# Values first from row-halved weight tiles, with 24 products of ones ahead of them, in a hybrid-attention layer on 8 cores

## The chip, the cores and the metric

The kernel runs on 8 cores of one Trainium2 chip (two dies of four cores). Each core has a matrix engine, TensorE (PE in the profile, its weight loads PEld), and VectorE (DVE), ScalarE (ACT), GpSimd (POOL) and SyncE (SP) beside it. The metric is the device time of one execution in microseconds (us), that of the slowest core.

## What is computed

One layer with two attention branches, for a prompt of 1024 rows and 64 new sample rows with a cache of 2048 rows, all float32. Around the change only its first part matters, the norm and the input projections:

```python
def rmsnorm(x, g):
    return x * rsqrt(mean(x * x, axis=-1) + EPS) * g

h = rmsnorm(x, g_mix)                      # x: rows x 1024
z = h @ w_in + b_in                        # 1024 columns of h to qa, ka, va, qb, kb, vb, fl, ga, gb
...
lf = log_sigmoid(fl)                       # forget gates, 8 heads
ya = sink_attention(qa, ka, va, ...)       # window attention, 2 key heads
yb = fox_attend(qb, kb, vb, cumsum(lf))    # full attention with forgetting
x = x + (sigmoid(ga) * (ya @ w_oa) + sigmoid(gb) * (yb @ w_ob)) @ w_out
y = rmsnorm(x + ffn(rmsnorm(x, g_ffn)), g_final)
```

Each core owns 128 prompt rows and 8 sample rows (136 rows, "own"), but it needs keys and values of all 1088 rows and computes them itself: no core talks to another.

## The kernel before

The program is written engine by engine, with counting semaphores between them; nothing schedules it but the order in which each engine's block is written.

**Weights.** All weights come as chunks of 128x1024 float32 (512 KB) in the order of the list `CHUNKS` (two chunks of queries, four of values `vb`, seven tiles `x` of the other cores' prompt rows, six more of queries, three of gates, `ka`, `va`, `kb`, ...). SyncE fetches them into `w_raw`, at first a ring of 5 slots: before it issues chunk i it waits until the chunk that held the slot is done with (`raw_free`). The own rows `x_first` come through ScalarE's queue, the parameters `par` (with the norm's weights g_mix) through SyncE's ahead of the chunks.

**Two accuracies.** Queries, gates and all later weights are multiplied in plain float32 (`own_block`, L554): 8 products of 128x128 weights with the own rows, 136 wide. Values and keys are computed for all rows in three float32r products instead (`three`, L541 to L543): both operands are split in a rounded high part and the rest, `w_hi`/`w_lo` and `h_hi`/`h_lo`. ScalarE makes the high part of a chunk (`split_hi`, L894), DVE the low one (`split_lo`, L1175).

**Norm.** The rows are multiplied by g_mix only. The factor 1/rms comes in when results are taken from PSUM. For each tile of rows x (in the order `ORDER`: own rows, sample rows, then seven prompt tiles) ScalarE squares (`square`), DVE adds 8 parts in three additions (`summed`, L1182 to L1189), TensorE multiplies the sums by ones (`statistics`, L577), ScalarE takes the root (`token_root`, L949), DVE inverts it (`token_inverse`). A prompt tile is scaled by g_mix on GpSimd (L488) once it has been squared; then ScalarE makes h_hi (`high`, L943) and DVE h_lo (`low`, L1196). DVE's `prepared(x)` is `summed(x)` and `low(x)`.

**Start of the program.** TensorE multiplies query blocks 0 and 1 with the own rows as they come (`h_own`, scaled by DVE in eight operations, L1241), spreads the own sums over all partitions (L596), then runs the value blocks: `value_block(c, x)` for column half c (the first 264 columns wide, with the 8 forget columns, the second 256) and tile x: (0,0), statistics(1), (0,1), (1,0), (1,1), and then for each prompt tile x = 2 to 8 (0,x), statistics(x), (1,x). Values rotate through PSUM banks 4 to 7; a block may start once DVE has taken the one four before it (`values_taken`, L1220 and L1222). A `vb` chunk holds 128 columns for all 1024 rows of the weight, so block (0, .) needs the first two chunks whole. Query blocks 0 and 1 are scaled by DVE into `q_tmp` (L1210), since `h_own` is multiplied by 1/rms only afterwards (L1259). After the values come queries 2 to 7, gates 0 to 2, the rows of 1/rms (L626), and the key blocks from `ka` on. ScalarE takes each query from PSUM in three operations (L906, L911) and each gate in one (L916), and splits `ka`, `va` and `kb` among them.

The 24 products, the order on ScalarE and DVE in this start, and the blocks from the first query to `ka` are the places of the change.

Of the kernel before, what the change touches and what calls it, by code (L numbers as in the profile page):

```python
# [59 lines left out]
Q_FIRST = 2  # L60
QUERY = [("qb", j) for j in range(4)] + [("qa", j) for j in range(4)]
CHUNKS = QUERY[:Q_FIRST] + [("vb", j) for j in range(4)] + [("x", t) for t in range(7)] + QUERY[Q_FIRST:]
# [39 lines left out]
for _j in range(Q_FIRST):  # L102
    DENSE.append((("q", _j), _j, "dve"))
# [4 lines left out]
for _j in range(Q_FIRST, 8):  # L108
    DENSE.append((("q", _j), _j % 3, "act"))
# [97 lines left out]
def build_program():  # L207
# [33 lines left out]
    with ExitStack() as ctx:  # L241
# [74 lines left out]
        q_tmp = place("q_tmp", [P, 4, OWN], at=V0)  # L316
# [104 lines left out]
        def half_of(t, i):  # L421
            name = CHUNKS[i]
            if name[0] == "vb":
                at, n = V_COLS[name[1] // 2]
                return t[:, at:at + KD * n].rearrange("p (k n) -> p k n", k=KD)[:, :, P * (name[1] % 2):P * (name[1] % 2) + P]
            at = 1024 * (SPLIT_INDEX[i] % PARTS)
            return t[:, at:at + 1024].rearrange("p (k n) -> p k n", k=KD)

# [18 lines left out]
        def _(sp):  # L447
            sp.dma_start(par[:, :], par_d).then_inc(par_landed, 16)
# [25 lines left out]
        def _(g):  # L474
            g.wait_ge(*landed_at(CH["qb", 0]))
            g.dma_start(wf_raw[:, :, :], wf_d.rearrange("p (k h) -> p k h", k=KD)).then_inc(wf_landed, 16)
            g.wait_ge(*landed_at(CH["vb", 1]))
# [5 lines left out]
            for t in range(7):  # L483
                tile = k8(w_raw, RAW_SLOT[CH["x", t]])
                g.wait_ge(squared, t + 3)
                if t == 0:
                    g.wait_ge(par_landed, 16)
# [41 lines left out]
        def _(pe):  # L529
# [49 lines left out]
            def value_block(c, x):  # L579
# [6 lines left out]
                for k in range(KD):  # L586
                    last = three(ps[0:w, DENSE[n][1], 0:V_COLS[c][1]], h_hi[:, k, c0:c0 + w], h_lo[:, k, c0:c0 + w], hi[:, k, :], lo[:, k, :], k == 0, k == KD - 1)
# [3 lines left out]
            def query_block(i, ready=None):  # L591
                own_block(GROUP_AT["q", i], CH[QUERY[i]], h_own, ready=ready)
# [12 lines left out]
            value_block(0, 1)  # L605
            parts_ready(CH["vb", 3])
            value_block(1, 0)
# [7 lines left out]
            for i in range(Q_FIRST, 8):  # L615
                query_block(i)
# [31 lines left out]
            def window_scores(u):  # L648
                b = 2 * u
                if u == 0:  # L650
                    pe.wait_ge(q_taken, Q_FIRST)
# [234 lines left out]
        def _(a):  # L886
            def split_hi(i):
# [6 lines left out]
                nc.scalar.copy(half_of(w_hi, i), k8(w_raw, RAW_SLOT[i])).then_inc(hi_done, 1)  # L894
# [100 lines left out]
            for i in range(2, 7):  # L995
                queries(i)
# [708 lines left out]
```

## Time and profile before

| | us |
|---|---|
| median of 3 runs | 390.91 (389.94 to 392.77) |
| the profiled execution's own time | 391.21 |
| its span on the slowest core, 3 | 389.6 |
| spans of the 8 cores | 384.1 to 389.6 |

The profile is that of one execution on all cores. A span is the time from a core's first instruction to its last; the execution's own time holds the launch around it too. A timeline row gives the start, the duration, the engine and line, what is written from what, and in brackets how long the engine idled before it and what released it. A TensorE product in float32 counts as two records.

### The profile page before, as it was taken

To read this page: it belongs to the slowest core of one execution; us is meant where nothing else is said; L and a number is where in the kernel's file an instruction comes from. 1 tells how busy PE (TensorE), PEld (TensorE's weight loads), DVE (VectorE), ACT (ScalarE), POOL (GpSimd) and SP (SyncE) were. 2 spreads that over 40 slices of the span, in tenths; PEclk is the share of its full clock that TensorE was granted. 3 is DMA by queue.
4 is the path that set the end of the run, shared out by engine and by line. 5 is a ranking of instruction groups with operands and counts; after the bars stand their busy time and mean duration, and the time that the engine had idled before them with its cause. 6 is when DMAs were issued, how large, how long until landed. Compare 5 with 4: busy or idle time off the path is not lost.

```text
span 389.6 us, 8230 instructions; the slowest of 8 cores (384.1 to 389.6 us)
## 1 busy us (share of the span) xinstructions
PE 365.8 (94%) x3085; PEld 349.3 (90%) x3085; DVE 164.4 (42%) x346; ACT 104.6 (27%) x223; POOL 32.2 (8%) x45
## 2 busy tenths in 40 slices
PE   1699999997999999999989999999999999999993
PEld 1599999997999999877768889999999999999992
DVE  6499989603317896425461214323222122111113
ACT  3464331136312336435444140113000000110000
POOL 0134250000100000710000000010000000000000
PEclk9989999998999999999999999999999999999997
DMA  7883237075500000799996399999999999998101
GB/s 206 294 216 115 80 101 230 6 243 183 218 0 2 0 3 1 196 342 284 317 343 220 111 262 328 329 344 341 290 325 293 283 291 277 285 286 282 59 2 58
DMA packets 22039, 78.33 MB, mean 201 GB/s; under 512 B 2856, under 2 KB 2984, under 8 KB 21864
## 3 DMA queue, kind: packets, MB, share of 16 engines
q1 hardware_dynamic: 20736, 73.91, 60.6%
q0 software_dynamic: 1120, 3.34, 3.0%
q8 instruction: 26, 0.43, 0.4%
q10 hardware_dynamic: 144, 0.56, 0.4%
q14 instruction: 13, 0.11, 0.1%
HBM read 76.18 MB, written 1.61 MB: 200 GB/s over the span
## 4 chain that ended last, share of the span: by engine, by line
PE 89%; DMA 4%; issue 2%; DVE 2%; ACT 1%; SPq 0%; DVEq 0%; ACTq 0%
PE ps L554 37%; PE ps L879 10%; PE ps L541 10%; PE ps L543 9%; PE ps L542 9%; DMA w_raw<-weights 4%; PE ps L700 2%; PE ps L669 2%; PE ps L728 2%; PE ps L776 1%; PE ps L835 1%; PE ps L722 1%; PE ps L626 1%; PE ps L816 0%; PE ps L657 0%
## 5 line engine op out<-in xcount | busy, mean ns | idle before, releaser
L554 PE MATMUL ps<-h,w_raw 128*128 128x136 f32 x704 | 81.9, 279 | 0.0
L554 PEld LDWEIGHTS ps<-h,w_raw 128*128 128x128 f32 x704 | 81.7, 190 | 0.0
L554 PE MATMUL ps<-h_own,w_raw 128*128 128x136 f32 x384 | 51.5, 294 | 11.0 <-DMA w_raw<-weights 8.2
L554 PEld LDWEIGHTS ps<-h_own,w_raw 128*128 128x128 f32 x384 | 49.2, 203 | 12.5 <-issue 12.3
L541 PE MATMUL ps<-w_hi,h_hi 128*128 128x264 f32 (+3 forms) x144 | 42.2, 293 | 3.4 <-DVE w_lo L1252 3.4
L543 PE MATMUL ps<-w_hi,h_lo 128*128 128x264 f32 (+3 forms) x144 | 41.4, 288 | 0.0
L542 PE MATMUL ps<-w_lo,h_hi 128*128 128x264 f32 (+3 forms) x144 | 41.3, 287 | 0.0
L879 PE MATMUL ps<-act,w_raw 128*128 128x136 f32 x352 | 40.9, 279 | 0.0
L879 PEld LDWEIGHTS ps<-act,w_raw 128*128 128x128 f32 x352 | 40.8, 190 | 0.0
L541 PE MATMUL ps<-h_hi,w_hi 128*128 128x384 f32 (+1 forms) x112 | 36.8, 328 | 0.0
L542 PE MATMUL ps<-h_lo,w_hi 128*128 128x384 f32 (+1 forms) x112 | 36.5, 326 | 0.0
L543 PE MATMUL ps<-h_hi,w_lo 128*128 128x384 f32 (+1 forms) x112 | 36.5, 326 | 0.0
L541 PEld LDWEIGHTS ps<-w_hi,h_hi 128*128 128x128 f32 (+1 forms) x144 | 26.9, 187 | 3.7 <-issue 3.7
L542 PEld LDWEIGHTS ps<-w_lo,h_hi 128*128 128x128 f32 (+1 forms) x144 | 27.0, 187 | 0.0
L543 PEld LDWEIGHTS ps<-w_hi,h_lo 128*128 128x128 f32 (+1 forms) x144 | 26.9, 187 | 0.0
L1152 ACT ACTIVATE silu_a<-silu_in 128x136 f32<-128x136 f32 x22 | 6.9, 316 | 65.3 <-DVE silu_in L1534 65.3
L1175 DVE TENSOR_TENSOR w_lo<-w_raw,w_hi 128x1024 fp32r<-128x1024 f32 x10 | 12.1, 1223 | 24.4 <-ACT w_hi L894 24.4
L541 PEld LDWEIGHTS ps<-h_hi,w_hi 128*128 128x128 f32 x112 | 21.0, 188 | 0.5 <-issue 0.3
L542 PEld LDWEIGHTS ps<-h_lo,w_hi 128*128 128x128 f32 x112 | 21.0, 188 | 0.0
L543 PEld LDWEIGHTS ps<-h_hi,w_lo 128*128 128x128 f32 x112 | 21.0, 188 | 0.0
L1534 DVE TENSOR_TENSOR up<-ps,rms 128x136 f32<-128x136 f32 x22 | 6.6, 299 | 32.5 <-PE ps L554 32.4
L1541 DVE TENSOR_TENSOR x<-ps,x 128x136 f32<-128x136 f32 x8 | 2.4, 300 | 35.1 <-PE ps L879 35.1
(249 smaller groups left out, 460.5 us busy)
## 6 DMA issues: line engine op xcount, KB each, us to landing
w_raw<-weights SPq DMA_DIRECT2D x132, 512.0 KB, 6.5
w_raw<-x_tiles SPq DMA_DIRECT2D x7, 512.0 KB, 4.5
window_bias_sb<-window_bias POOLq DMA_DIRECT2D x1, 1024.0 KB, 5.3
x_first<-x_own ACTq DMA_DIRECT2D x1, 544.0 KB, 4.8
x_own_sb<-x_own POOLq DMA_DIRECT2D x1, 544.0 KB, 11.6
y<-y_sb SPq DMA_DIRECT2D x2, 272.0 KB, 2.2
bv_rows<-b_values POOLq DMA_DIRECT2D x1, 260.0 KB, 6.5
x_smp<-x_sample_rows SPq DMA_DIRECT2D x1, 256.0 KB, 12.0
```

The costliest lines, as they stand in the source:

```text
L541: nc.tensor.matmul(out, l_hi, r_hi, start=start, stop=False)
L542: nc.tensor.matmul(out, l_hi, r_lo, start=False, stop=False)
L543: return nc.tensor.matmul(out, l_lo, r_hi, start=False, stop=stop)
L554: last = nc.tensor.matmul(ps[:, DENSE[n][1], 0:OWN] if out is None else out, w[:, k, :], x[:, y, 0:OWN], start=y == 0, stop=y == len(kts) - 1)
L626: last = nc.tensor.matmul(ps[:, DENSE[n][1], P * (t % 4):P * (t % 4) + w], inv_tok[0:w, t:t + 1].broadcast_to([w, P]), ident[0:w, 0:w], st ...
L669: nc.tensor.matmul(ps[:, 2 * e + c, :], qb[rows, p, :], k_t[rows, p, cols], start=True, stop=False)
L700: last = nc.tensor.transpose(ps[:, 4 + half, P * x:P * x + P], src, ident)
L728: last = nc.tensor.matmul(ps[rows, PV_BANK[v], 0:P], v_tok[:, kt, dims], src[:, 256 * kt + P * e:256 * kt + P * e + P], start=kt == 0, sto ...
L879: last = nc.tensor.matmul(ps[:, DENSE[n][1], 0:OWN], k8(w_raw, RAW_SLOT[i])[:, t % 8, :], act[:, k, :], start=k == 0, stop=k == NFF - 1)
L1152: nc.scalar.activation(silu_a[:, j % 2, :], silu_in[:, j % 2, :], ACT.Silu).then_inc(silu_ready, 1)
L1175: nc.vector.tensor_tensor(half_of(w_lo, i), k8(w_raw, RAW_SLOT[i]), half_of(w_hi, i).bitcast(F32), ALU.subtract).then_inc(lo_done, 1)
L1534: nc.vector.tensor_tensor(dst[:, j % 2, :], ps[:, DENSE[n][1], 0:OWN], rms[:, 1, :], ALU.mult).then_inc(emptied["dve"], 1)
```

## The change

The order of `CHUNKS` becomes: values, prompt tiles, all eight queries, gates. A `vb` chunk now holds 256 columns for half of the rows of the weight (512 of 1024), so the first value block can start on the first chunk, and asks for the second after 4 of its 8 steps. TensorE starts with 24 products of the tile of ones with itself, into a part of bank 7 that nothing reads, and then runs (0,0), the spread of the own sums, (0,1), statistics(0), (1,0), statistics(1), (1,1). `x_first` is fetched first on SyncE's queue and `par` on ScalarE's. The own rows' h_hi is made by ScalarE from `x_first` in eight scaled copies (L943 was one cast of `h_own`). The sample rows are scaled by g_mix on GpSimd into a tensor of their own, not on DVE. Queries are all multiplied after the values with the fully scaled `h_own`, and `q_tmp` and the operations around it are gone; `h_own` is scaled by 1/rms after the first four value blocks have been taken. ScalarE takes all eight queries and the first gate before it splits `ka`.

```diff
-CHUNKS = QUERY[:Q_FIRST] + [("vb", j) for j in range(4)] + [("x", t) for t in range(7)] + QUERY[Q_FIRST:]
+CHUNKS = [("vb", j) for j in range(4)] + [("x", t) for t in range(7)] + QUERY
...
         def _(sp):
-            sp.dma_start(par[:, :], par_d).then_inc(par_landed, 16)
+            sp.dma_start(x_first[:, :, :], xown_d.rearrange("p (k n) -> p k n", k=KD)).then_inc(own_landed, 16)
...
         def _(g):
-            g.wait_ge(*landed_at(CH["qb", 0]))
             g.dma_start(wf_raw[:, :, :], wf_d.rearrange("p (k h) -> p k h", k=KD)).then_inc(wf_landed, 16)
-            g.wait_ge(*landed_at(CH["vb", 1]))
+            g.wait_ge(par_landed, 16)
+            g.wait_ge(smp_landed, 16)
+            nc.gpsimd.tensor_tensor(smp_scaled_x[:, :, :], x_smp[:, :, :], par[:, PAR["g_mix"]:PAR["g_mix"] + KD].unsqueeze(2).broadcast_to([P, KD, DEC]), ALU.mult).then_inc(smp_scaled, 1)
...
                 for k in range(KD):
+                    if x == 0 and k % 4 == 0:
+                        parts_ready(CH["vb", 2 * c + k // 4])
...
-            query_block(0, xg_ready)
+            pe.wait_ge(ones_filled, 1)
+            for _ in range(24):
+                nc.tensor.matmul(ps[:, 7, 384:512], ones[:, :], ones[:, :], start=True, stop=True)
+            pe.wait_ge(wf_ready, 1)
+            value_block(0, 0)
             pe.wait_ge(sums_ready, 1)
             nc.tensor.matmul(ps[:, 3, 0:OWN], ones[:, :], own_sum[:, :], start=True, stop=True).then_inc(own_spread, 1)
-            query_block(1)
+            value_block(0, 1)
             pe.wait_ge(root_ready, 1)
             statistics(0)
-
-            parts_ready(CH["vb", 1])
-            pe.wait_ge(wf_ready, 1)
-            value_block(0, 0)
+            value_block(1, 0)
             statistics(1)
-            value_block(0, 1)
-            parts_ready(CH["vb", 3])
-            value_block(1, 0)
             value_block(1, 1)
...
             pe.wait_ge(own_scaled, 1)
-            for i in range(Q_FIRST, 8):
-                query_block(i)
+            for i in range(8):
+                own_block(GROUP_AT["q", i], CH[QUERY[i]], h_own)
...
             def high(x):
                 c0, w = TILE[ORDER[x]]
                 if x == 0:
-                    a.wait_ge(xg_ready, KD)
-                    src = h_own[:, :, 0:P]
-                elif x == 1:
+                    a.wait_ge(par_landed, 16)
+                    a.wait_ge(own_landed, 16)
+                    for k in range(KD):
+                        last = nc.scalar.activation(h_hi[:, k, c0:c0 + w], x_first[:, k, 0:P], ACT.Copy, scale=par[:, PAR["g_mix"] + k:PAR["g_mix"] + k + 1])
+                    last.then_inc(h_hi_done, 1)
+                    return
...
-            for i in range(2, 7):
+            a.wait_ge(bias_scaled, 1)
+            for i in range(8):
                 queries(i)
+            gate(GATES_TURNOVER[0])
             split_hi(CH["ka", 0])
-            queries(7)
+            gate(GATES_TURNOVER[1])
             split_hi(CH["va", 0])
-            gate(GATES_TURNOVER[0])
+            gate(GATES_TURNOVER[2])
             split_hi(CH["kb", 0])
-            gate(GATES_TURNOVER[1])
-            gate(GATES_TURNOVER[2])
...
             values_taken(1, 0)
             values_taken(1, 1)
+            nc.vector.tensor_tensor(h_own[:, :, :], h_own[:, :, :], inverse[:, :].unsqueeze(1).broadcast_to([P, KD, OWN]), ALU.mult).then_inc(own_scaled, 1)
```

Where the instructions stand. First TensorE, at the start of the program, before:

```order
L554 MATMUL ps<-h_own,w_raw 128x136 x8
L596 MATMUL ps<-own_sum,ones 128x136
L554 MATMUL ps<-h_own,w_raw 128x136 x8
L577 MATMUL ps<-ones,own_sum 128x1
L541 MATMUL ps<-w_hi,h_hi 128x264
L542 MATMUL ps<-w_lo,h_hi 128x264
L543 MATMUL ps<-w_hi,h_lo 128x264
```

and TensorE at the same place now (line numbers of the changed kernel are one higher here):

```order
L596 MATMUL ps<-ones 128x128 x24
L542 MATMUL ps<-w_hi,h_hi 128x264
L543 MATMUL ps<-w_lo,h_hi 128x264
L544 MATMUL ps<-w_hi,h_lo 128x264
L542 MATMUL ps<-w_hi,h_hi 128x264
```

The two query blocks have left the start, and the values stand first behind the 24 products. Next, TensorE around the statistic of the sample tile (`tile_sum`, 64 wide), before:

```order
L541 MATMUL ps<-w_hi,h_hi 128x264
L542 MATMUL ps<-w_lo,h_hi 128x264
L543 MATMUL ps<-w_hi,h_lo 128x264
L577 MATMUL ps<-ones,tile_sum 64x1
L541 MATMUL ps<-w_hi,h_hi 64x264
L542 MATMUL ps<-w_lo,h_hi 64x264
L543 MATMUL ps<-w_hi,h_lo 64x264
```

and TensorE around the same statistic now:

```order
L542 MATMUL ps<-w_hi,h_hi 128x256
L543 MATMUL ps<-w_lo,h_hi 128x256
L544 MATMUL ps<-w_hi,h_lo 128x256
L578 MATMUL ps<-ones,tile_sum 64x1
L542 MATMUL ps<-w_hi,h_hi 64x256
L543 MATMUL ps<-w_lo,h_hi 64x256
L544 MATMUL ps<-w_hi,h_lo 64x256
```

It stood after the first value block (264 columns, own rows) and stands after the third (256 columns, own rows). Last, ScalarE from the roots of the own rows to the first prompt tile's h_hi, before:

```order
L968 ACTIVATE root<-ps,eps 128x136
L894 CAST w_hi<-w_raw 128x8x128
L971 CAST w_hi<-wf_raw 128x8x8
L949 ACTIVATE root_tok<-ps,eps 128x1
L906 ACTIVATE qb<-q_tmp,b_q 128x128
L911 ACTIVATE qb_s<-q_tmp,b_q 64x8 x2
L925 ACTIVATE sq<-x_smp 128x512
L943 CAST h_hi<-x_smp 128x8x64
```

and ScalarE from there to the first prompt tile's h_hi now (`w_raw` in the squares is a prompt tile):

```order
L971 ACTIVATE root<-ps,eps 128x136
L891 CAST w_hi<-w_raw 128x1024
L946 ACTIVATE root_tok<-ps,eps 128x1
L946 ACTIVATE root_tok<-ps,eps 64x1
L923 ACTIVATE sq<-w_raw 128x1024 x2
L940 CAST h_hi<-w_raw 128x8x128
```

Queries and the sample tile have left this stretch; the root of the sample tile (64x1) stands directly ahead of the squares of the first two prompt tiles, as it did at the end of the longer list before.

## Rows read from the trace of the kernel before

**Rows 1.** The page's first part, TensorE over the span of core 3.

```profile
PE 365.8 (94%) x3085; PEld 349.3 (90%) x3085; DVE 164.4 (42%) x346; ACT 104.6 (27%) x223; POOL 32.2 (8%) x45
```

**Rows 2.** Spans and granted clock of cores 2 and 3.

```profile
core 2: 388.8 us, clock 0.992
core 3: 389.6 us, clock 0.986
```

**Rows 3.** Timeline of TensorE, core 3: start, duration, line, idle before and releaser.

```profile
8.21 3.96 PE L554 MATMUL ps<-h_own,w_raw 128*128 128x136 f32 x16 [8.21 <-DMA w_raw<-weights]
...
18.97 0.36 PE L541 MATMUL ps<-w_hi,h_hi 128*128 128x264 f32 x1 [3.38 <-DVE w_lo L1252]
...
32.63 0.36 PE L541 MATMUL ps<-w_hi,h_hi 128*128 128x264 f32 x1
...
74.57 14.99 PE L554 MATMUL ps<-h_own,w_raw 128*128 128x136 f32 x128
92.24 3.53 PE L554 MATMUL ps<-h_own,w_raw 128*128 128x136 f32 x16 [2.69 <-ACT qa_s L911]
95.61 2.31 PE L626 MATMUL ps<-consts_sb,inv_tok 128*128 128x128 f32 x18
97.85 0.41 PE L541 MATMUL ps<-h_hi,w_hi 128*128 128x320 f32 x1
```

**Rows 4.** Timeline of TensorE, core 2.

```profile
18.13 0.36 PE L541 MATMUL ps<-w_hi,h_hi 128*128 128x264 f32 x1 [2.11 <-DVE w_lo L1252]
...
21.20 0.28 PE L577 MATMUL ps<-ones,tile_sum 128*64 128x1 f32 x2
...
32.56 0.36 PE L541 MATMUL ps<-w_hi,h_hi 128*128 128x264 f32 x1 [0.74 <-DVE v_tok L1222]
...
74.50 14.99 PE L554 MATMUL ps<-h_own,w_raw 128*128 128x136 f32 x128
...
97.32 0.42 PE L541 MATMUL ps<-h_hi,w_hi 128*128 128x320 f32 x1
```

**Rows 5.** Timeline of ScalarE, core 3, the split of `ka`.

```profile
90.13 1.04 ACT L894 CAST w_hi<-w_raw 128x1024 fp32r<-128x1024 f32 x1 [5.24 <-DMA w_raw<-weights]
```

**Rows 6.** Windows of core 3: us, busy by engine, granted clock, DMA, GB/s.

```profile
20.00:22.00 2.00, 2.00 (x12) 2.00 (x11) 1.30 (x4) 0.98 (x3) 0.00 (x0) 0.52 0.94 265
22.00:24.00 2.00, 2.00 (x12) 1.76 (x12) 2.00 (x3) 1.96 (x4) 0.00 (x0) 0.62 0.95 205
```

**Rows 7.** Timeline of TensorE, core 0, the third gate.

```profile
91.76 2.09 PE L554 MATMUL ps<-h_own,w_raw 128*128 128x136 f32 x16 [2.74 <-ACT qa_s L911]
```

**Rows 8.** Timeline of ScalarE, core 2.

```profile
7.83 1.11 ACT L922 ACTIVATE sq<-x_first 128x1088 f32<-128x1088 f32 x1 [4.77 <-DMA x_first<-x_own]
...
17.22 0.39 ACT L906 ACTIVATE qb<-q_tmp,b_q 128x128 f32<-128x128 f32 x1
...
24.07 0.25 ACT L949 ACTIVATE root_tok<-ps,eps 64x1 f32<-64x1 f32 x1
24.84 1.06 ACT L930 ACTIVATE sq<-w_raw 128x1024 f32<-128x1024 f32 x1 [0.53 <-DMA w_raw<-x_tiles]
```

**Rows 9.** Timeline of DVE, core 3, the arrival of the own rows.

```profile
5.94 1.69 DVE L1241 TENSOR_SCALAR h_own<-x_first,par 128x136 f32<-128x136 f32 x8 [0.99 <-DMA x_first<-x_own]
```

**Rows 10.** Timeline of DVE, core 2, the first prompt tile and the taking of block (0,0).

```profile
26.00 0.69 DVE L1182 TENSOR_TENSOR sq<-sq 128x512 f32<-128x512 f32 x1 [0.27 <-ACT sq L930]
26.80 1.93 DVE L1184 TENSOR_TENSOR sq<-sq 128x256 f32<-128x256 f32 x1
28.84 1.80 DVE L1189 TENSOR_TENSOR tile_sum<-sq 128x128 f32<-128x128 f32 x1
30.56 1.21 DVE L1196 TENSOR_TENSOR h_lo<-w_raw,h_hi 128x1024 fp32r<-128x1024 f32 x1
...
31.83 0.47 DVE L1222 SCALAR_TENSOR_TENSOR v_tok<-ps,inv_tok,bv_rows 128x256 f32<-128x256 f32 x1
```

**Rows 11.** Timeline of GpSimd, core 2, the scaling of two prompt tiles.

```profile
26.11 4.38 POOL L488 TENSOR_TENSOR w_raw<-w_raw,par 128x1024 f32<-128x1024 f32 x2 [9.83 <-ACT sq L930]
```

More of the change, by code:

```diff
@@ L107 @@
 LAST_VALUES = DENSE[-1][0]
-for _j in range(Q_FIRST, 8):
+for _j in range(8):
     DENSE.append((("q", _j), _j % 3, "act"))
@@ L1230, in _ @@
             nc.vector.memset(one[:, :], 1.0).then_inc(one_filled, 1)
-            nc.vector.memset(ones[:, :], 1.0)
+            nc.vector.memset(ones[:, :], 1.0).then_inc(ones_filled, 1)
             nc.vector.memset(qa_s[:, :], 0.0)
@@ L1241, in _ @@
                 nc.vector.tensor_scalar(h_own[:, k, :], x_first[:, k, :], par[:, PAR["g_mix"] + k:PAR["g_mix"] + k + 1], None, ALU.mult).then_inc(xg_ready, 1)
-            summed(0)
-            low(0)
+            v.wait_ge(xg_ready, KD)
+            low(0)
+            v.wait_ge(wf_hi_done, 1)
+            nc.vector.tensor_tensor(v_part(w_lo, 0)[:, :, 2 * P:2 * P + HEADS], wf_raw[:, :, :], v_part(w_hi, 0)[:, :, 2 * P:2 * P + HEADS].bitcast(F32), ALU.subtract).then_inc(wf_ready, 1)
+            split_lo(CH["vb", 0])
+            split_lo(CH["vb", 1])
+            summed(0)
+            low(1)
+            summed(1)
+            split_lo(CH["vb", 2])
+            split_lo(CH["vb", 3])
+            token_inverse(0)
             nc.vector.tensor_scalar(b_q[:, :], par[:, PAR["b_q"]:PAR["b_q"] + 8], SCALE, None, ALU.mult).then_inc(bias_scaled, 1)
-            split_lo(CH["vb", 0])
             v.wait_ge(root_ready, 1)
@@ L1248, in _ @@
             v.wait_ge(inverted, 1)
-            query(0)
-            split_lo(CH["vb", 1])
-            v.wait_ge(wf_hi_done, 1)
-            nc.vector.tensor_tensor(v_part(w_lo, 0)[:, :, 2 * P:2 * P + HEADS], wf_raw[:, :, :], v_part(w_hi, 0)[:, :, 2 * P:2 * P + HEADS].bitcast(F32), ALU.subtract).then_inc(wf_ready, 1)
-            token_inverse(0)
-            summed(1)
-            nc.vector.tensor_tensor(x_smp[:, :, :], x_smp[:, :, :], par[:, PAR["g_mix"]:PAR["g_mix"] + KD].unsqueeze(2).broadcast_to([P, KD, DEC]), ALU.mult).then_inc(smp_scaled, 1)
-            query(1)
-            low(1)
-            v.wait_ge(emptied["dve"], EMPTIED[GROUP_AT["q", 1]][1])
-            nc.vector.tensor_tensor(h_own[:, :, :], h_own[:, :, :], inverse[:, :].unsqueeze(1).broadcast_to([P, KD, OWN]), ALU.mult).then_inc(own_scaled, 1)
-            split_lo(CH["vb", 2])
-            split_lo(CH["vb", 3])
             token_inverse(1)
-            v.wait_ge(q_taken, Q_FIRST)
             v.wait_ge(bv_landed, 16)
@@ L1589, in weight_stream @@
     for j in range(4):
-        s[CH["vb", j]] = tiles(w_in, VB + P * j)
+        columns = w_in[512 * (j % 2):512 * (j % 2) + 512, VB + 256 * (j // 2):VB + 256 * (j // 2) + 256]
+        s[CH["vb", j]] = columns.reshape(4, P, 256).transpose(1, 0, 2).reshape(P, 8, P)
     for j in range(NFF):
```

68 lines of the change are left out of this document (26 added, 42 removed).

## The prediction

> **What bounds the kernel now.** I read the head of the page first: TensorE multiplies for 94% of the span [rows 1]. So only what TensorE waits for, what it runs at half clock and what is multiplied needlessly can be won. Then the cores: they end within a few us of each other, core 3 last at 389.6, core 2 behind it at 388.8 [rows 2]. Then TensorE's timeline [rows 3, 4]. The reader is to see three kinds of loss. Ahead of the values TensorE waits: on core 3 it starts at 8.21, and its first block of 8 multiplications takes 3.96 us, where later ones take (89.55 - 74.57) / 8 = 1.87 (89.55 is 92.24 less its wait of 2.69). The first value block starts at 18.97 after a wait of 3.38, on core 2 at 18.13. Near 90 us the third gate waits 2.69 for a query that ScalarE has not taken: ScalarE stood before the split of `ka`, whose weights landed at 90.13 [rows 5]. And after waits the clock falls: it was granted at 0.52 and 0.62 of full speed from 20 to 24 us, a mix of the levels 2.4 and 1.2 GHz [rows 6]. The first dip cost 2 x 0.48 + 2 x 0.38 = 1.7 us; I take 1.6 for a dip. Core 0 waited 2.74 us at the same gate and shows none (2.09 us for the block against 3.53 on core 3) [rows 3, 7], so a wait below 3 us need not bring one.
>
> Between these the timeline is rigid. From the first block of the first prompt tile to the queries it is 74.57 - 32.63 = 41.94 us on core 3 and 74.50 - 32.56 = 41.94 on core 2; from the key block of `ka` to the end 389.6 - 97.85 = 291.75 and 388.8 - 97.32 = 291.5 [rows 2 to 4]. Within the first stretch DVE stays ahead, so the new 1.3 us of scaling h_own there (1088 elements, by the 1.21 us of a 1024-element operation [rows 10]) should hide. So two things decide: when the first prompt tile starts, and what lies between the queries and `ka`.
>
> **Part 1, an earlier start of the values.** The own rows land at 7.83 on core 2 and at 5.94 on core 3 [rows 8, 9]; the transfer moves from one queue's head to another's, which I cost at nothing, since the same bytes go ahead of the first weights. Then eight scaled copies on ScalarE, a form the trace lacks. Bounds: 1.0 us (the cast of as many elements [rows 5]) and 3.1 (eight times the 0.39 of a 128x128 activation [rows 8]). The latter is the nearest row, but it counts an instruction's whole way, of which back to back a part overlaps, so I take 8 x 0.3 = 2.4. On core 2: 10.2. DVE then makes h_lo (1.2), the low part of w_forget (some 0.2) and the low part of the first half of the weights (1.2): TensorE starts at 12.9, 5.2 us sooner than now. A value block is 41.94 / 14 = 3.0. The second half's low part is due at 14.1, before TensorE needs it at 14.4. The first block ends at 15.9. DVE sums the own squares (three additions, the first 0.7 as with the prompt tile [rows 10], the others shorter, 1.6 with their gaps) until 15.7 and makes the sample tile's low part until 16.4; second block 16.4 to 19.4; statistic 0.2; third block 19.6 to 22.6. The sample product now runs on GpSimd, where DVE may have to stand aside: 0 to 1.0 us (half of 2.19, the mean of the two twice wider ones [rows 11]); much of it falls into time in which DVE waits for ScalarE, so I take 0.3. So the third block ends at S = 22.9. On core 3 all this is 1.9 sooner, S = 21.0.
>
> **The 24 products** write no result and lie in the first wait. Eight multiplications are 1.87 us at the full level and 3.96 at the start, so 24 take 5.6 to 11.9, from 1.4 on (the ones are among DVE's first fills; an estimate). Since only the first block was slow, I take 7.5, an end near 9: hidden. If all were slow they would end at 13.3 and delay core 2 by 0.4, core 3 by 2.3. What they buy is the first value blocks at the full level instead of double time, already in the sum; what they cannot cover is 9 to 12.9 on core 2, a wait in which the clock may fall again (0 to 1.6).
>
> **Part 2, what is late next.** This decides. ScalarE's row holds token_root(1) ahead of the squares of the first prompt tile, and the statistic it waits for stood after the first value block and now stands after the third. So the prompt tile's preparation cannot start before S. From S: the statistic's product 0.3 and its signal 0.1, the root 0.25, and then as core 2's rows have it now: square at 24.84, DVE's first addition at 26.00, TensorE at 32.56, 7.7 us [rows 4, 8, 10]. Together S + 8.3. The chain is long since GpSimd scales two tiles in 4.38 us and DVE's additions of 256 and 128 elements take 1.93 and 1.80 in that time, though the one of 512 took 0.69 [rows 10, 11]; then h_lo 1.21, and the taking of the block that holds the bank, to the end of its 0.47. TensorE has only the fourth value block to do: it is free at S + 3.2 and waits 5.1 us. Now it waits 0.74 there. The first prompt tile thus starts at 31.2 on core 2 (now 32.56) and 29.3 on core 3 (now 32.63).
>
> The Trainium skill (SBUF — State Buffer, Who interferes with whom) says that a DVE operation with two SBUF inputs and a GpSimd operation that reads SBUF exclude each other for a whole instruction. The 1.93 and 1.80 agree. Without such exclusion the tile's scaling would bound: S + 1.8 + 2.2 + 1.05 + 1.2 + 0.7 = S + 7.0, 1.3 less.
>
> After 5.1 us of waiting I expect the dip on every core: bounds 0 (core 0 after 2.74) and 2.1 (the first block's 3.96 less 1.87), taken 1.6. [...]
>
> **Part 3, queries to `ka`.** Now: six queries, three gates, the inverse rows (97.85 - 95.61 = 2.24), a wait and a dip, 23.3 on core 3 and 22.8 on core 2 [rows 3, 4]. Afterwards eight queries and three gates, 11 x 1.87 = 20.5, and 2.2: 22.7, if no wait is left. ScalarE's new row takes all queries before it splits `ka`, so the third gate's bank is free. `ka` is fetched when the seventh query's weights are used, 7 x 1.87 = 13.1, lands 6.3 later (90.13 less 74.57 + 5 x 1.87) and is split in 1.05 + 1.2 us: ready at 21.7, needed at 22.7. Two more query blocks cost 3.7; the wait and the dip give back 3.7 on core 2, 4.1 on core 3.
>
> **Sum.** Core 2: 31.2 + 1.6 + 41.9 + 22.7 + 291.5 = 388.9 (now 388.8). Core 3: 29.3 + 1.6 + 41.9 + 22.7 + 291.75 = 387.3 (now 389.6). The late cores set the time: 388.9 against 389.6. The profiled execution took 391.21, 1.6 beyond its span, so 390.5; it lies 0.3 above the median of the three runs, 390.91, so I predict 390.2.
>
> **Rivals.** (A) *The lead passes through.* If the first prompt tile is ready by S + 3.2, core 2 starts it at 26.1 without a dip and ends 6.7 earlier: 382.2, a time of 383.5. For it: squares and scaling of the other tiles run ahead of TensorE. Against: the row on ScalarE. 0.12, with halves of it (a shorter preparation, no dip) down to 387. (B) *Slower: the weights fall behind.* Eleven blocks in a row take 512 KB every 1.87 us through five slots. At present `ka` has 1.0 us to spare. If the last landings take 9.3 us instead of 6.3, TensorE waits 2.0 and the clock dips, 1.6: 390.2 + 3.6 = 393.8, slower than now; it decides from a landing of 7.3 us on. For it: transfers took 6.3 where 4 blocks (7.5 us) are the allowance. Against: now, too, nine blocks run that way without a wait for weights. 0.12. (C) *The clock is not held.* On the late cores it falls between the products of ones and the values, and half clock costs 1.6 in the first blocks, at most 2.1: 391.8 to 392.3, since S moves. For it: the wait of 3.4 on core 3 that brought a dip. Against: core 2 waited 2.11 without one. 0.16. The forecast itself: 0.60; its own range, by copies (1.4 less, 0.8 more), exclusion (0.3 less, 0.7 more) and dip (1.6 less, 0.5 more), is 388.5 to 391.5.
>
> **Chances.** A measurement of this kernel can tell about 1% from no change, so 387.0 and 394.8 are the bounds. Faster: A and a part of the forecast's low end, 0.15. Slower than 394.8 takes B with C: 0.05. Within 1%: 0.80. The range leaves out the far end of A and B with C: 386.2 to 393.0.
>
> **What would show it.** Right: TensorE's first value block near 11 to 13 us; one wait of 4 to 6 us before the first prompt tile's block, released through DVE, and a clock below 0.7 behind it; the statistic of the sample tile just before the fourth value block; no wait at the third gate; 22.7 us from the first query to `ka`, and some 291.5 from there. Wrong: the first prompt tile starting before 28 us (A), a wait for weights between queries and `ka` (B), or 24 products that are still running when the weights are ready.

## The result and the profile after

The changed kernel takes 393.25 us (median of 13 runs) against 390.86 (13 runs) of the kernel before: 1.0049 of its time, with an interval of [1.0032, 1.0066]. It is slower by half a per cent, within the 1% that I called "same". I had predicted 390.2, in a range of 386.2 to 393.0; the time lies 0.25 above the range. Two of the 13 runs (451.7 and 452.65 us) were slowed by a lowered clock on one die; medians here count such runs, ratios leave them out, and the median of the other eleven is 393.03. The profiled execution took 392.56, 1.6 beyond its longest span.

The head of the page and the cores, after:

```profile
span 391.0 us, 8322 instructions; the slowest of 8 cores (387.3 to 391.0 us)
## 1 busy us (share of the span) xinstructions
PE 371.8 (95%) x3133; PEld 356.0 (91%) x3133; DVE 162.5 (42%) x343; ACT 105.9 (27%) x230; POOL 33.3 (9%) x46
```

```profile
core 0: 391.0 us, clock 0.977
...
core 2: 388.1 us, clock 0.993
core 3: 387.3 us, clock 0.989
```

TensorE is busy longer than in [rows 1], 371.8 us instead of 365.8. The products of ones are 7.0 us of busy time, more than the whole difference, so busy time says nothing here about useful work. Core 2 ends 0.7 earlier and core 3 2.3 earlier than in [rows 2]. Core 0, now the slowest, has the lowest clock. Its TensorE timeline, which answers to [rows 3, 4]:

```profile
1.51 6.99 PE L596 MATMUL ps<-ones 128*128 128x128 f32 x48 [1.51 <-DVE ones L1217]
12.19 0.56 PE L542 MATMUL ps<-w_hi,h_hi 128*128 128x264 f32 x1 [3.69 <-DVE w_lo L1169]
...
17.60 0.63 PE L600 MATMUL ps<-own_sum,ones 128*128 128x136 f32 x2
...
24.12 0.28 PE L578 MATMUL ps<-ones,tile_sum 128*64 128x1 f32 x2
...
32.35 0.56 PE L542 MATMUL ps<-w_hi,h_hi 128*128 128x264 f32 x1 [5.01 <-DVE v_tok L1208]
...
77.09 20.55 PE L555 MATMUL ps<-h_own,w_raw 128*128 128x136 f32 x176
97.48 2.31 PE L624 MATMUL ps<-consts_sb,inv_tok 128*128 128x128 f32 x18
99.72 0.42 PE L542 MATMUL ps<-h_hi,w_hi 128*128 128x320 f32 x1
```

And the same engine on core 2:

```profile
1.51 8.41 PE L596 MATMUL ps<-ones 128*128 128x128 f32 x48 [1.51 <-DVE ones L1217]
12.02 0.36 PE L542 MATMUL ps<-w_hi,h_hi 128*128 128x264 f32 x1 [2.11 <-DVE w_lo L1169]
...
22.78 0.28 PE L578 MATMUL ps<-ones,tile_sum 128*64 128x1 f32 x2
...
31.01 0.36 PE L542 MATMUL ps<-w_hi,h_hi 128*128 128x264 f32 x1 [5.01 <-DVE v_tok L1208]
...
74.49 20.55 PE L555 MATMUL ps<-h_own,w_raw 128*128 128x136 f32 x176
...
97.12 0.42 PE L542 MATMUL ps<-h_hi,w_hi 128*128 128x320 f32 x1
```

Read the two side by side. Both start the values at 12, some 6 us earlier than in [rows 4]. On core 2 the first block lasts 3.0 us and the statistic of the sample tile stands at 22.78. On core 0 the first block lasts from 12.19 to 17.60, 5.4 us, and the statistic stands at 24.12. Behind it both have the same fixed course: 8.23 us to the first prompt tile, of which TensorE waits 5.01. From that tile to the first query it is 43.48 us on core 2 and 44.74 on core 0, where [rows 3, 4] have 41.94; what lies above 41.94 is the price of the clock's fall, since no other wait stands in the stretch. Then both take 22.63 to `ka`, with no wait at the third gate.

The windows of core 0 (us of the window; busy us and instructions of each engine; the granted clock is the third number from the end) show where the two stretches come from, and answer to [rows 6]:

```profile
10.00:12.00 2.00, 0.00 (x0) 0.00 (x0) 2.00 (x3) 1.54 (x3) 0.00 (x0) 0.81 1.05 342
12.00:14.00 2.00, 1.81 (x8) 1.84 (x9) 1.91 (x2) 1.80 (x4) 1.88 (x3) 0.50 0.96 270
14.00:16.00 2.00, 2.00 (x11) 2.00 (x10) 1.79 (x5) 1.33 (x2) 0.71 (x2) 0.50 0.97 286
...
30.00:32.00 2.00, 0.00 (x0) 0.00 (x0) 2.00 (x4) 1.47 (x2) 0.56 (x2) 0.93 0.00 0
32.00:34.00 2.00, 1.65 (x7) 1.68 (x8) 2.00 (x4) 0.52 (x1) 1.62 (x1) 0.50 0.69 197
```

TensorE had been idle since 8.50 when the clock fell from 2.4 to 1.2 GHz (0.81 in 10 to 12, then 0.50), before the values; and it fell again towards the end of the 5 us wait (0.93, then 0.50). Core 2's values come at nearly the same time, but its products of ones ran for 8.41 us instead of 6.99, its wait was 2.11 instead of 3.69, and it kept its clock. The early fall is on five of the eight cores, those that waited 2.20 to 4.08 us for their values; cores 2, 3 and 6, with 0.93 to 2.11, have none. That it comes from products that are done too soon is shown by prompt_tile_first_36 below, where 36 of them hold the clock on every core. Core 6 met the second fall earlier in its wait (its first prompt tile starts at 29.70):

```profile
26.00:28.00 2.00, 0.00 (x0) 0.00 (x0) 2.00 (x2) 0.86 (x2) 1.63 (x1) 0.82 0.00 0
28.00:30.00 2.00, 0.30 (x1) 0.33 (x2) 2.00 (x6) 1.86 (x2) 0.93 (x1) 0.50 0.12 12
```

There more of the half clock falls on idle time, and the stretch to the queries is 43.92 us: 1.98 lost instead of core 0's 2.80. Over the eight cores the loss behind the same wait of 5.01 us is 1.54 to 2.80.

### The profile page after: what moved, and what is told of

It is laid out like the page before. It is cut to its first block, busy times and chain, and to the rows that moved or that the text cites. A ratio compares the mean times of both kernels' runs of the same rounds, so it can differ in the third digit from the quotient of the medians.

```text
span 391.0 us, 8322 instructions; the slowest of 8 cores (387.3 to 391.0 us)
## 1 busy us (share of the span) xinstructions
PE 371.8 (95%) x3133; PEld 356.0 (91%) x3133; DVE 162.5 (42%) x343; ACT 105.9 (27%) x230; POOL 33.3 (9%) x46
## 4 chain that ended last, share of the span: by engine, by line
PE 91%; DVE 3%; ACT 2%; issue 2%; DMA 1%; DVEq 0%; ACTq 0%
PE ps L555 39%; PE ps L876 10%; PE ps L542 10%; PE ps L544 9%; PE ps L543 9%; PE ps L697 2%; PE ps L666 2%; PE ps L725 2%; DMA par<-params 1%; PE ps L773 1%; PE ps L832 1%; PE ps L719 1%; PE ps L624 1%; ACT h_hi L931 1%; DVE sq L1178 0%
## 5 line engine op out<-in xcount | busy, mean ns | idle before, releaser
L542 PE MATMUL ps<-w_hi,h_hi 128*128 128x264 f32 (+3 forms) x144 | 44.3, 307 | 8.7 <-DVE v_tok L1208 5.0
L555 PE MATMUL ps<-h_own,w_raw 128*128 128x136 f32 x384 | 47.1, 281 | 0.1
L555 PEld LDWEIGHTS ps<-h_own,w_raw 128*128 128x128 f32 x384 | 45.3, 190 | 1.4 <-issue 1.2
L544 PE MATMUL ps<-w_hi,h_lo 128*128 128x264 f32 (+3 forms) x144 | 42.9, 298 | 0.0
L543 PE MATMUL ps<-w_lo,h_hi 128*128 128x264 f32 (+3 forms) x144 | 42.9, 298 | 0.0
L542 PEld LDWEIGHTS ps<-w_hi,h_hi 128*128 128x128 f32 (+1 forms) x144 | 28.7, 199 | 9.1 <-issue 9.1
L543 PEld LDWEIGHTS ps<-w_lo,h_hi 128*128 128x128 f32 (+1 forms) x144 | 28.7, 199 | 0.0
L544 PEld LDWEIGHTS ps<-w_hi,h_lo 128*128 128x128 f32 (+1 forms) x144 | 28.6, 198 | 0.0
L1169 DVE TENSOR_TENSOR w_lo<-w_raw,w_hi 128x1024 fp32r<-128x1024 f32 x10 | 13.0, 1312 | 24.5 <-ACT w_hi L891 24.4
```

The costliest lines, as they stand in the source:

```text
L542: nc.tensor.matmul(out, l_hi, r_hi, start=start, stop=False)
L543: nc.tensor.matmul(out, l_hi, r_lo, start=False, stop=False)
L544: return nc.tensor.matmul(out, l_lo, r_hi, start=False, stop=stop)
L555: last = nc.tensor.matmul(ps[:, DENSE[n][1], 0:OWN] if out is None else out, w[:, k, :], x[:, y, 0:OWN], start=y == 0, stop=y == len(kts) - 1)
L1169: nc.vector.tensor_tensor(half_of(w_lo, i), raw_part(i), half_of(w_hi, i).bitcast(F32), ALU.subtract).then_inc(lo_done, 1)
```

## The experiments

Theory 1 is the account above: the lead at the start is eaten by the wait for the first prompt tile, whose preparation stands behind the sample tile's statistic; the waits cost a second time by the clock; and ScalarE's new order around `ka` gives a part back. Theory 2 is in each case the rival that is named. The comparisons are with the kernel before, on the same chip.

### stat_early: the sample tile's statistic one block earlier

```diff
             statistics(0)
-            value_block(1, 0)
             statistics(1)
+            value_block(1, 0)
             value_block(1, 1)
```

> The changed kernel with the sample tile's statistic moved ahead of the third value block, nothing else. Theory 1 (the wait of 5.0 us ahead of the first prompt tile hangs on that statistic): the statistic comes some 2.5 us sooner (it must wait for the own tile's root), TensorE waits 2.1 to 2.6 us instead of 5.0, the dip behind it shrinks or goes: 389.3 to 391.0 us, against 393.25 for the changed kernel. Theory 2 (the preparation of the prompt tile is bound by something else, its landing or the exclusion of DVE and GpSimd): wait 5.0, time 392.7 to 393.8. Theory 3 (the time comes from the early half clock alone): 392.7 to 393.8 as well, with a shorter wait.

Measured: 389.67 us, 0.9978 [0.9964, 0.9993]. The wait of 5.01 shrank to 2.2 to 2.4 on every core, and the first prompt tile started 27.1 to 30.7. Cores 3 and 6 came through without a fall of the clock (41.94 to the queries); on the others it still cost 1.5. TensorE on core 3:

```profile
28.84 0.36 PE L542 MATMUL ps<-w_hi,h_hi 128*128 128x264 f32 x1 [2.18 <-DVE v_tok L1208]
```

So it is the statistic that releases the prompt tile.

### gap_filled: 22 products of ones in the wait

```diff
             value_block(1, 1)
+            for _ in range(22):
+                nc.tensor.matmul(ps[:, 0, 384:512], ones[:, :], ones[:, :], start=True, stop=True)
```

> The changed kernel with 22 products of ones (4.9 us at the full level) put between the fourth value block and the first prompt tile's, in a bank that nothing uses then; the wait stays, TensorE only no longer idles in it. Theory 1 (the half clock behind the wait costs 1.5 to 2.8 us on each core): the prompt tile starts as late as before, but the clock is at 1.00 from there, and the time falls to 390.6 to 391.8 us. Theory 2 (the clock falls whatever TensorE does there, by load of the die): the clock stays low there and the time is 393.0 to 394.

Measured: 390.48 us, 0.9990 [0.9972, 1.0008], just below the times expected by theory 1. Nothing starts earlier; only the clock is held. TensorE on core 0:

```profile
25.96 5.07 PE L608 MATMUL ps<-ones 128*128 128x128 f32 x44
31.14 0.36 PE L542 MATMUL ps<-w_hi,h_hi 128*128 128x264 f32 x1
```

From the first prompt tile to the queries it is 41.93 to 41.95 us on every core, and from 24 to 90 us every clock is 1.00. The late fall of the clock is thus worth 0.6% of the time (0.9990 against 1.0049), some 2.3 us (with both intervals, 1.3 to 3.3). The early one is still there on six cores (core 0 waits 3.50 us for its values, and its clock is 0.50 from 12 to 14 us).

### gate_order_only: the kernel before with ScalarE's new order

```diff
-            for i in range(2, 7):
+            for i in range(2, 8):
                 queries(i)
+            gate(GATES_TURNOVER[0])
             split_hi(CH["ka", 0])
-            queries(7)
+            gate(GATES_TURNOVER[1])
             split_hi(CH["va", 0])
-            gate(GATES_TURNOVER[0])
+            gate(GATES_TURNOVER[2])
             split_hi(CH["kb", 0])
-            gate(GATES_TURNOVER[1])
-            gate(GATES_TURNOVER[2])
```

> The kernel before with only ScalarE's new row around the queries: query 7 and gate 0 are taken ahead of the split of ka. Theory 1: the wait of 2.0 to 2.8 us at the third gate and its dip go, ka starts 18.9 to 19.3 us after the first query instead of 20.7 to 23.6: 386.5 to 387.8 us. Theory 2 (the split of ka comes too late anyway, the wait only moves there): 389.5 to 391.2.

Measured: 386.50 us, 0.9891 [0.9873, 0.9909]. TensorE on core 3, against the four last lines of [rows 3]:

```profile
74.07 16.84 PE L554 MATMUL ps<-h_own,w_raw 128*128 128x136 f32 x144
90.75 2.31 PE L626 MATMUL ps<-consts_sb,inv_tok 128*128 128x128 f32 x18
92.99 0.42 PE L541 MATMUL ps<-h_hi,w_hi 128*128 128x320 f32 x1
```

Nine blocks run without a break, 18.92 us from the first query to `ka` instead of 97.85 - 74.57 = 23.3. This one part of the change alone makes the kernel before faster by 1.1%.

### old_gate_order: the changed kernel with ScalarE's old order

```diff
-            for i in range(8):
+            for i in range(7):
                 queries(i)
-            gate(GATES_TURNOVER[0])
             split_hi(CH["ka", 0])
-            gate(GATES_TURNOVER[1])
+            queries(7)
             split_hi(CH["va", 0])
-            gate(GATES_TURNOVER[2])
+            gate(GATES_TURNOVER[0])
             split_hi(CH["kb", 0])
+            gate(GATES_TURNOVER[1])
+            gate(GATES_TURNOVER[2])
```

> The changed kernel with ScalarE's old row around the queries put back: query 7 and gate 0 are taken behind the split of ka. Theory 1 (the row alone took 4.2 us off the kernel before, and the new start lost that and more): the third gate waits 1.5 to 2.8 us again and the clock dips behind it; first query to ka 24.2 to 27.3 us instead of 22.6; 395.5 to 397.8 us. Theory 2 (with two more query blocks the weights of ka land ahead of the wait, and the row is worth little here): 393 to 394.5.

Measured: 396.32 us, 1.0131 [1.0102, 1.0161]. The wait is back, here TensorE on core 0:

```profile
96.05 3.32 PE L555 MATMUL ps<-h_own,w_raw 128*128 128x136 f32 x16 [2.93 <-ACT qa_s L904]
99.16 2.78 PE L624 MATMUL ps<-consts_sb,inv_tok 128*128 128x128 f32 x18
```

On cores 0, 3, 6 and 7 the clock fell behind this wait as well (some 27 us from the first query to `ka`), on the others it did not (some 25). The new start with its order of queries is therefore a loss of 1.3%; ScalarE's order gives back 0.8 of it.

### prompt_tile_first: the first prompt tile's preparation ahead of the statistics

ScalarE:

```diff
-            token_root(0)
-            token_root(1)
             square(2)
...
             high(2)
+            token_root(0)
+            token_root(1)
```

DVE:

```diff
             split_lo(CH["vb", 3])
+            summed(2)
+            low(2)
             token_inverse(0)
...
-            token_inverse(1)
             v.wait_ge(bv_landed, 16)
...
-            prepared(2)
             values_taken(0, 0)
+            token_inverse(1)
             values_taken(0, 1)
```

(`b_q` and `inverse` are made behind these.)

> The changed kernel with the first prompt tile prepared ahead of the two roots: ScalarE squares and splits it before it takes the roots of the own and the sample tile, DVE sums it and makes its low part before it inverts the own tile's root; the statistic stays where it is. Theory 1: the wait ahead of the prompt tile falls from 5.0 to under 1.5 us and its dip goes: 385.5 to 388.5 us. Theory 2 (DVE only moves its load, and the next tiles or the second halves of the weights come late in turn): 389.5 to 393.

Measured: 387.20 us (386.4 for the four runs in the ratio), 0.9886 [0.9861, 0.9911]. The first prompt tile starts at 25.5 to 28.9, with waits of at most 1.04 us around it, and no clock falls behind it: from it to the first query it is 41.93 to 41.95 on every core. TensorE on core 6, the slowest:

```profile
28.90 0.36 PE L542 MATMUL ps<-w_hi,h_hi 128*128 128x264 f32 x1 [0.61 <-DVE v_tok L1208]
```

The early fall remains on four cores. Core 6 has the longest wait for its values, 3.92 us, and its clock is 0.53 from 12 to 16 us. The length of the wait alone does not decide: core 0 lost its clock behind 2.15 us, core 1 kept it behind 2.69.

### no_products: the changed kernel without the 24 products

```diff
             pe.wait_ge(ones_filled, 1)
-            for _ in range(24):
-                nc.tensor.matmul(ps[:, 7, 384:512], ones[:, :], ones[:, :], start=True, stop=True)
             pe.wait_ge(wf_ready, 1)
```

> The changed kernel without the 24 products of ones. Theory 1 (the slowest cores lose the clock in the wait behind the products anyway): the first value block runs at half clock on every core, third block's end 2 to 2.6 us later on the cores that keep the clock now, nearly the same on the slowest: spans of the fast cores rise by 2, the time by 0 to 1.2: 393.2 to 394.5. Theory 2 (the products hold the clock for all): 395 to 396.

Measured: 393.36 us, 1.0049 [1.0026, 1.0072], the ratio of the changed kernel itself. TensorE on core 0:

```profile
12.47 0.56 PE L542 MATMUL ps<-w_hi,h_hi 128*128 128x264 f32 x1 [12.47 <-DVE w_lo L1167]
16.74 0.40 PE L598 MATMUL ps<-own_sum,ones 128*128 128x136 f32 x2
```

Without them the first block takes 4.3 us on core 0 and 5.4 on core 4, the slowest here; with them 3.0 on core 2, whose values come 2.1 us behind them, and 5.4 on core 0, where they come 3.7 us behind. Products that end too soon help some cores and not those that set the time: the statistic stands at 24.6 us on the worst core here, and at 24.1 with them. By time the 24 products were worth nothing that these intervals can tell.

### prompt_tile_first_36: both mended

`prompt_tile_first` with 36 products at the start instead of 24.

> The kernel with the first prompt tile prepared ahead of the roots, and 36 products of ones instead of 24. Theory 1 (the rest of the early loss is the half clock behind the wait between the products and the values, 2.4 us on the cores whose weights land late): the products end 2.6 us later, near 11 to 12.5, the wait behind them is under 2 us, no core is below 0.9 granted clock from 8 to 24 us: 384.0 to 386.2 us, below both kernels. Theory 2 (they delay the values on the early cores, or the clock falls all the same): 387 to 388.5.

Measured: 385.86 us, 0.9843 [0.9818, 0.9868], the fastest of all, 1.6% below the kernel before and, 0.9843 over 1.0049, 2% below the changed one. TensorE on core 0:

```profile
1.51 10.16 PE L596 MATMUL ps<-ones 128*128 128x128 f32 x72 [1.51 <-DVE ones L1217]
13.61 0.36 PE L542 MATMUL ps<-w_hi,h_hi 128*128 128x264 f32 x1 [0.48 <-DVE w_lo L1169]
```

No core waits over 1.4 us ahead of a value block, and the clock is 1.00 on all of them from 8 to 40 us. The order on ScalarE alone had brought the kernel before to 0.9891 (gate_order_only), so the whole new start, with both its faults mended, adds about 0.5% to that.

### clock_held: the changed kernel with both waits filled

`gap_filled` with 36 products at the start instead of 24.

> The changed kernel with 22 products in the wait ahead of the first prompt tile and 36 instead of 24 at the start: both waits stay, only the clock should not fall. Theory 1: against the run with the filled wait (390.5) the slowest cores win the early dip, up to 2.4 us: 388.0 to 389.6 us, and the difference to 393.25 is what the clock costs in this kernel. Theory 2 (the early dip is not what sets the slowest core): 390.0 to 391.

Measured: 393.33 us, 1.0039 [1.0014, 1.0063]. The expectation (388.0 to 389.6) was missed by 3.7 us. The start did what was expected (clock 1.00 from 8 to 40 us, 41.93 to 41.96 to the queries, `ka` at 94.5 to 97.0). But from `ka` to the end it took up to 294.5 us where the changed kernel and gap_filled take 291.0 to 291.9: near 228 us TensorE stopped inside a block, on seven cores, waiting for nothing that the profile shows. Two explanations: a place in TensorE's program (theory 1, since 12 more products move all that follows), or the held clock with its earlier transfers (theory 2).

### held_with_46 and filled_with_58: length of the program against clock

The first has clock_held's start, but fills the wait with 10 wide products, so that the program is as long as gap_filled's. The second has gap_filled's start, but fills with 34 narrow ones, so that the program is as long as clock_held's.

```diff
-            for _ in range(22):
-                nc.tensor.matmul(ps[:, 0, 384:512], ones[:, :], ones[:, :], start=True, stop=True)
+            for _ in range(10):
+                nc.tensor.matmul(ps[:, 0, 0:280], ones[:, :], ones[:, 0:70].unsqueeze(1).broadcast_to([P, 4, 70]), start=True, stop=True)
```

```diff
-            for _ in range(22):
-                nc.tensor.matmul(ps[:, 0, 384:512], ones[:, :], ones[:, :], start=True, stop=True)
+            for _ in range(34):
+                nc.tensor.matmul(ps[:, 0, 384:467], ones[:, :], ones[:, 0:83], start=True, stop=True)
```

> As clock_held (36 products of ones at the start, the wait before the first prompt tile filled), but the filling is 10 products 280 columns wide instead of 22 of 128 columns, so TensorE's program is as long up to the later blocks as that of gap_filled (46 extra products), while its clock history is that of clock_held. Theory 1 (the unexplained wait near 228 us on the block ps<-oa,w_raw goes with the place in TensorE's instruction stream, which 12 more products moved): no such wait on any core at that block, span less key block of ka 291.0 to 291.9, time 0.990 to 0.998 of before. Theory 2 (it goes with the clock being held from the start, or with the weights' transfers running earlier against TensorE): the wait of 0.8 to 1.7 us near 228 us is there on most cores, tail 292 to 294.5, ratio 1.000 to 1.006.

> As gap_filled (24 products of ones at the start), but the filling is 34 products 83 columns wide instead of 22 of 128 columns, so TensorE's program is as long up to the later blocks as that of clock_held (58 extra products), while its start is that of gap_filled. Theory 1 (place in the instruction stream): the wait near 228 us on the block ps<-oa,w_raw appears, 0.8 to 1.7 us on most cores, tail 292 to 294.5, ratio 1.000 to 1.008 of before. Theory 2 (held clock or earlier transfers): no such wait, tail 291.0 to 291.9, ratio 0.996 to 1.001 as gap_filled.

Measured: nothing by time. The medians are 420.47 us with 46 products and 424.85 with 58, but the kernel before took 417.77 in the same batch, so no ratio was taken. In the traces no core stops at that block with 46 products; with 58 seven of eight do, for 0.8 to 1.9 us. The pair that follows repeats this where the times can be compared. (The 34 narrow products took 7.72 us, each as long as one of 128 columns, and delayed the first prompt tile by 2.3 us, so this kernel's time would have told little anyway.)

### held_with_46_again and clock_held_again: the pair on one chip

> The kernel of held_with_46 once more, since every clock of that batch was disturbed and its times tell nothing. Theory 1 (place in TensorE's instruction stream): no wait near 228 us on the block ps<-oa,w_raw, span less key block of ka 291.0 to 291.9 on every core, time 0.990 to 0.998 of before, and below clock_held_again of this batch by 1 to 3.5 us. Theory 2 (held clock or earlier transfers): wait and ratio as in clock_held, 1.000 to 1.006.

> The kernel of clock_held beside held_with_46_again on the same chip. Both theories: the wait of 0.8 to 1.7 us near 228 us on the block ps<-oa,w_raw on most cores, 1.66 us on the worst, ratio 1.001 to 1.006. If the wait is gone here, it does not belong to the program and both theories fall.

Measured: 390.00 us, 0.9970 [0.9946, 0.9995], for 46 products, and 393.33 us, 1.0068 [1.0050, 1.0086], for 58 (expected 1.001 to 1.006). Both start alike. TensorE on core 5 of clock_held_again:

```profile
226.75 0.82 PE L555 MATMUL ps<-oa,w_raw 128*128 128x136 f32 x5
230.05 0.61 PE L555 MATMUL ps<-oa,w_raw 128*128 128x136 f32 x3 [2.48 <-issue]
```

and of held_with_46_again:

```profile
227.79 1.17 PE L555 MATMUL ps<-oa,w_raw 128*128 128x136 f32 x8
```

The windows of the first behind its stop:

```profile
228.00:230.00 2.00, 0.00 (x0) 0.00 (x0) 0.00 (x0) 0.00 (x0) 0.00 (x0) 1.00 1.04 277
230.00:232.00 2.00, 1.95 (x12) 1.95 (x13) 0.30 (x1) 0.36 (x2) 0.00 (x0) 0.73 0.99 270
232.00:234.00 2.00, 2.00 (x11) 2.00 (x10) 0.30 (x1) 0.00 (x0) 0.00 (x0) 0.50 0.92 277
```

Theory 2 fell, since both kernels hold the clock alike and only one stops; theory 1 held, here and in the batch before. On all eight cores the stop parts the same block behind its fifth record, for 0.6 to 2.5 us, and on core 5 the clock fell behind it as well: 295.27 us from `ka` to the end against 291.02. The other kernel has no stop there and one of 0.33 us in another block, on core 7.

The kernel with 46 products is also what clock_held was meant to be: both waits stay, the clock is held in both, and there is no stop. Its 0.9970 against the 1.0049 of the changed kernel is the price of the clock there, 0.8% or some 3 us. Of that the late fall has 0.6% (gap_filled); what is left for the early one, 0.2%, lies within the intervals.

## Why the prediction was right or wrong

The forecast failed in what the clock costs on the core that sets the time. The dip behind the wait was put at 1.6 us and cost 2.80 there, and the early fall of the clock was put at nothing in the sum, where it delayed that core by some 1.2. By its own steps:

- **What bounds the kernel.** Right. The stretches are rigid: 22.63 us from the queries to `ka` (22.7 predicted), 291.0 to 291.4 from there (291.5 and 291.75).
- **The start of the values** at 12.9 on core 2 and 11.0 on core 3: 12.02 and 11.11. The eight scaled copies took 2.45 us (taken 2.4), but what released them was the parameters (at 7.00 us on core 0, 6.83 on core 2), not the own rows, whose landing at 7.83 I had reckoned with. Two intermediate figures were also added up 0.1 too high (10.2 and the three parts of 2.6 give 12.8, not 12.9; the landing of `ka` is 6.2, not 6.3), which decides nothing.

```profile
7.00 2.45 ACT L931 ACTIVATE h_hi<-x_first,par 128x128 fp32r<-128x128 f32 x8 [3.94 <-DMA par<-params]
```

- **The sample product on GpSimd**, 0 to 1.0 us for TensorE: 0 to some 0.8. DVE pays on every core. On core 2 the product and DVE's addition of 544 elements met, which took 1.57 us; that addition takes 0.71 on core 0:

```profile
12.32 2.10 POOL L480 TENSOR_TENSOR smp_scaled_x<-x_smp,par 128x512 f32<-128x512 f32 x1 [10.02 <-DMA x_smp<-x_sample_rows]
```

```profile
13.43 1.57 DVE L1176 TENSOR_TENSOR sq<-sq 128x544 f32<-128x544 f32 x1
```

  On core 0 the product took only 1.03 us, but DVE's low parts of the weights beside it took 3.41 for two, where 2.35 is what two take later on core 2. On core 6 one of them takes 1.23 before the product and 2.01 beside it:

```profile
9.19 1.23 DVE L1169 TENSOR_TENSOR w_lo<-w_raw,w_hi 128x1024 fp32r<-128x1024 f32 x1
11.05 2.01 DVE L1169 TENSOR_TENSOR w_lo<-w_raw,w_hi 128x1024 fp32r<-128x1024 f32 x1 [0.63 <-ACT w_hi L891]
```

  TensorE waited 0.75 for the own sums on core 2, and 0.94 for the low part on core 6, of which the longer operation is 0.78. The rule cited from the Trainium skill (SBUF — State Buffer, Who interferes with whom) is borne out by 1.57 us against 0.71 and 2.01 against 1.23.
- **S**, the end of the third block, at 22.9 and 21.0: 22.78 on core 2, 21.36 on core 3, but 24.12 on core 0. On core 2 two misses cancel, which is luck: the values started 0.9 sooner than predicted, and the second block, behind the 0.75 us of waiting, 0.3 later (16.70 against 16.4).
- **What is late next: S + 8.3, a wait of 5.1.** Right on every core: 8.23, and 5.01 to 5.02. DVE's additions of 1.93 and 1.80 us stand in the chain as in [rows 10].

```profile
26.60 1.93 DVE L1178 TENSOR_TENSOR sq<-sq 128x256 f32<-128x256 f32 x1
28.64 1.80 DVE L1183 TENSOR_TENSOR tile_sum<-sq 128x128 f32<-128x128 f32 x1
```

- **The dip, 1.6, bounds 0 to 2.1. This step was mis-sized.** It cost 1.54 to 2.80 us, 1.54 on core 2 but 2.80 on core 0. I had the price from a single dip [rows 6] and the upper bound from a single block [rows 3]; how much of a stretch at half clock falls on the wait and how much on work differs from core to core, as the windows of cores 0 and 6 show. gap_filled puts it at 2.3 us of the time.
- **The early fall of the clock, left out of the sum and held as rival C** with a chance of 0.16. Its mechanism came true on five cores, early ones (1 and 5) as well as late ones (0, 4 and 7). I let the absence of a dip after 2.11 us on core 2 speak for all of them, where core 0 now waits 3.69. The first block took 5.4 us on core 0 instead of 3.0, and S came at 24.12 instead of the 22.9 of the sum; from the values' start to S it is 11.93 there and 10.76 on core 2. Rival C had this at 391.8 to 392.3, with the dip still at 1.6.
- **Queries to `ka`: 22.7, with no wait at the third gate.** Right. In the kernel before this stretch took 20.68 to 23.58 us, 22.5 in the mean of the eight cores, so two more query blocks cost about what the wait and the dip gave back. Both sides were run: gate_order_only wins 1.1% without the two blocks, old_gate_order loses 0.8% without the new order.

The sum in place of mine, for the core that sets the time: 32.35 + 2.80 + 41.94 + 22.63 + 291.28 = 391.0, where I had 31.2 + 1.6 + 41.9 + 22.7 + 291.5 = 388.9 for core 2. Of the 2.1 between them 1.15 is the start of the first prompt tile and 1.2 the dip, with 0.25 back in the rest. Core 2 itself ended at 388.1. So the course was right, but core 2 stood for the core that sets the time, while another one, whose values came only 0.17 us later, paid for the clock twice.

Between the predicted 390.2 and the measured 393.25 lie 3.05 us. The span holds 2.1 of them. Another 0.3 I had taken off because the median of the kernel before lay below its profiled execution; now it lies 0.7 above it. In eight other runs of the changed kernel the slowest core took 391.2 to 392.3 us instead of 391.0; no trace of those was kept, so why stays open.

Rival A (the lead passes through) did not happen, but prompt_tile_first shows that only the order on ScalarE and DVE stood against it. Rival B (the weights fall behind) did not occur: seven cores have 22.62 or 22.63 us from the queries to `ka`, and core 1 waited 0.5 for the low part of `ka` (23.20).

The Trainium skill (TensorE: Matmul & The Clock Gate, HAM oscillation — how this bites in real kernels) warns that a wait of the array is paid again as half clock behind it. The runs agree in kind: filling the wait with useless products, without moving anything, was worth 2.3 us. In size they do not: the kernel of that section loses half of 1.67 us at each wait, an estimate of 0.8 us by its figures, and here a wait of 5.01 us cost 1.54 to 2.80. The measurement decides.

## What to carry to other kernels

A stage that starts earlier is worth nothing until what it frees has been followed to the next wait: here 6 us of lead on core 2 became 5 us of waiting, because one small operation (a root of 64 values) stood in front of the next tile's squares. Price a wait of the matrix engine twice, once as itself and once for the clock behind it, and take the price from the core on which it is longest, since the slowest core sets the time. Fillers that keep the clock up must reach to the work on the latest core, and they lengthen the program, so read the whole trace again after adding them.

## What the runs showed that I had not expected

- **Twelve more products early in the program can cost 1% at 228 us.** 46 extra products: 0.9970 of before; 58 with the same start: 1.0068. The stop is marked "issue" (TensorE waits for nothing that the profile shows) and stands at one place of the program on all cores. The page of the changed kernel lists among its DMA queues (packets, MB, share of 16 engines)

```profile
q8 instruction: 26, 0.43, 0.4%
```

  some 16 KB a packet; in clock_held_again on core 5 one of them moved between 226.5 and 227.0 us, while the weights kept the DMA engines at a share of 1.05. That TensorE waited for its own instructions behind the weights is what this suggests; it was not shown, and it is not the whole account, since held_with_46_again has such a packet at 227.5 to 228.0 and no stop.
- **Such a stop can look like an effect of an edit far away.** The changed kernel has none there on any core, so it explains nothing of the result; the kernel before has one of 1.09 us on core 6, which isn't its slowest, and one of 0.27 on core 3, which is.
- **The granted clock reads 1.00 while TensorE still runs at half pace from its first work on.** In no_products core 0 gets 7 records done in 1.53 us, in prompt_tile_first_36, after 72 records of ones, 13 in 1.52. The same window, first of no_products, then of the other:

```profile
12.00:14.00 2.00, 1.53 (x7) 1.56 (x8) 1.66 (x3) 1.57 (x2) 0.96 (x1) 1.00 0.98 285
```

```profile
12.00:14.00 2.00, 1.52 (x13) 1.34 (x12) 2.00 (x2) 1.92 (x4) 1.93 (x4) 1.00 0.87 260
```

  So the first stretch has to be judged by the durations, not by the clock's column.
